# Hi-hi and hi-lo products joined into 512-column matmuls in four projections of an encoder, with transposes moved into neighbouring weight slabs

**Trace summary.** One profiled execution on the slowest core, in us unless ns is written; L12 is line 12 of the kernel. 1 busy time (PEld: TensorE's weight loads), 2 busy tenths in 40 slices (PEclk: granted clock), 3 DMA queues, 4 the chain that ended last, 5 costly groups with the idle time before them and its releaser, 6 DMA issues.

```text
span 1630.6 us, 22692 instructions
## 1 busy us (share of the span) xinstructions
PE 1614.5 (99%) x8505; PEld 1378.7 (85%) x8505; DVE 1264.6 (78%) x1068; ACT 1035.8 (64%) x908; POOL 61.1 (4%) x58
## 2 busy tenths in 40 slices
PE   9999999999999999999999999999999999999997
PEld 7998989998887798888888888888888888888886
DVE  7876655554567764799888888888888888888897
ACT  6443444544356544677777777777777777777775
POOL 1000000000000101100000000000000000000100
PEclk9999999999999999999999999999999999999999
DMA  9644535555554354799999999999979999999993
GB/s 360 211 149 155 173 112 181 181 184 200 160 189 146 130 214 167 286 391 378 380 394 369 378 401 368 371 387 368 382 293 359 389 371 363 398 379 379 389 412 151
DMA packets 226635, 474.72 MB, mean 291 GB/s; under 512 B 8040, under 2 KB 53312, under 8 KB 226576
## 3 DMA queue, kind: packets, MB, share of 16 engines
q1 hardware_dynamic: 222016, 459.05, 77.1%
q0 software_dynamic: 3104, 10.66, 1.8%
q10 hardware_dynamic: 1456, 4.20, 0.6%
HBM read 466.01 MB, written 7.87 MB: 291 GB/s over the span
## 4 chain that ended last, share of the span: by engine, by line
PE 92%; DVE 4%; ACT 1%; issue 1%; DMA 1%; SPq 1%; POOL 0%; POOLq 0%; ACTq 0%; DVEq 0%
PE ps L2452 37%; PE ps L2475 18%; PE ps L1943 15%; PE ps L1909 9%; PE ps L2226 4%; PE ps L1929 3%; DVE w_lo L402 2%; PE ps L2460 1%; PE ps L2119 1%; PE ps L2139 1%; ACT w_hi L398 1%; DMA raw<-in_ev_w_in 1%; PE ps L2252 0%; PE ps L2073 0%; PE ps L2440 0%
## 5 line engine op out<-in xcount | busy, mean ns | idle before, releaser
L402 DVE TENSOR_TENSOR w_lo<-raw,w_hi 128x2048 fp32r<-128x2048 f32 x429 | 977.0, 2290 | 219.3 <-ACT w_hi L398 218.0
L398 ACT ACTIVATE w_hi<-raw 128x2048 fp32r<-128x2048 f32 x429 | 822.0, 1918 | 288.8 <-PE ps L2452 107.4
L2452 PE MATMUL ps<-w_hi,e_hi 128*128 128x512 f32 x896 | 355.2, 396 | 0.9 <-DVE w_lo L402 0.8
L2452 PE MATMUL ps<-w_hi,e_lo 128*128 128x512 f32 x896 | 349.6, 390 | 0.0
L2452 PE MATMUL ps<-w_lo,e_hi 128*128 128x512 f32 x896 | 349.0, 390 | 0.0
L2452 PEld LDWEIGHTS ps<-w_hi,e_hi 128*128 128x128 f32 x896 | 168.4, 188 | 38.2 <-DVE w_lo L402 3.1
L2452 PEld LDWEIGHTS ps<-w_hi,e_lo 128*128 128x128 f32 x896 | 168.2, 188 | 36.0
L2452 PEld LDWEIGHTS ps<-w_lo,e_hi 128*128 128x128 f32 x896 | 168.4, 188 | 33.2
L2475 PE MATMUL ps<-w_hi,at_hi 128*128 128x512 f32 x448 | 175.9, 393 | 0.3 <-DVE w_lo L402 0.3
L2475 PE MATMUL ps<-w_hi,at_lo 128*128 128x512 f32 x448 | 174.5, 389 | 0.0
L2475 PE MATMUL ps<-w_lo,at_hi 128*128 128x512 f32 x448 | 174.5, 389 | 0.0
(11 more groups left out here) (372 smaller groups left out, 1724.7 us busy)
## 6 DMA issues: line engine op xcount, KB each, us to landing
raw<-in_moe_w_up SPq DMA_DIRECT2D x112, 1024.0 KB, 7.4
raw<-in_moe_w_gate SPq DMA_DIRECT2D x110, 1024.0 KB, 7.1
raw<-in_moe_w_down SPq DMA_DIRECT2D x110, 1024.0 KB, 6.9
raw<-in_xa_wkv SPq DMA_DIRECT2D x16, 1024.0 KB, 5.1
raw<-in_ev_w_in SPq DMA_DIRECT2D x12, 1024.0 KB, 11.9
raw<-in_od_w_in SPq DMA_DIRECT2D x12, 1024.0 KB, 5.0
raw<-in_ffd_w_gate SPq DMA_DIRECT2D x11, 1024.0 KB, 5.1
raw<-in_ffd_w_up SPq DMA_DIRECT2D x11, 1024.0 KB, 5.1
```

The lines of the kernel that those rows point to most:

```text
L398: nc.scalar.activation(w_hi[:, n % CUT, :], at_, ACT.Copy).then_inc(hi_cut, 1)
L402: nc.vector.tensor_tensor(w_lo[:, n % CUT, :], place(n, r, behind)[0], w_hi[:, n % CUT, :].bitcast(F32), ALU.subtract).then_inc(lo_cut, 1)
L2452: mm = T.matmul(ps[:, bank, :], s, m, start=(h == 0 and k == 0 and j == 0), stop=(h == 1 and k == 3 and j == 2))
```

**Starting point.**

| what | value |
|---|---|
| time, median of 3 runs | 1632.79 us (1632.74 to 1633.04) |
| the profiled execution's own time | 1632.57 us |
| its span | 1630.6 us |
| granted TensorE clock, mean | 0.997 of full speed |
| TensorE (PE) busy | 1614.5 us, 99% |
| VectorE (DVE) busy | 1264.6 us, 78% |
| ScalarE (ACT) busy | 1035.8 us, 64% |
| chain that ended last: PE | 92% (L1943 15%, L1909 9%, L1929 3%) |
| HBM | 474.72 MB, mean 291 GB/s |

**Reference program.**

```python
def memory_cross_attention(h, mem_n, wq, wkv, wo):
    q = (h @ wq).reshape(B, L, XA_HEADS, XA_HD)
    k, v = split_cols(mem_n @ wkv, (D, D))
    s = jnp.einsum('blhd,bmhd->bhlm', q, k) * (XA_HD ** -0.5)
    p = jax.nn.softmax(s, axis=-1)
    return jnp.einsum('bhlm,bmhd->blhd', p, v).reshape(B, L, D) @ wo

def swiglu(h, w_gate, w_up, w_down):
    return (jax.nn.silu(h @ w_gate) * (h @ w_up)) @ w_down

def reference(...):
    mem_n = rms_norm(mem, mem_norm_g)
    # layer 0
    x = x + even_token_mixer(rms_norm(x, ...), ...)       # short convolution and retention heads
    x = x + memory_cross_attention(rms_norm(x, ...), mem_n, ...)
    x = x + swiglu(rms_norm(x, ...), ...)                 # dense, 2816 wide
    # layer 1
    x = x + diff_attention_mixer(rms_norm(x, ...), ...)
    x = x + memory_cross_attention(rms_norm(x, ...), mem_n, ...)
    x = x + moe_swiglu(rms_norm(x, ...), ...)             # top 2 of 8 experts, 3584 wide
    return rms_norm(x, final_norm_g)
```

**Change tried.** Five things are changed.

1. In `k0`, `q0`, `q1` and `fgu`, `wide_slab` takes the place of `fm_slab`. The high and low parts of the activation now lie in one tensor (`a_hl`, `m_hl`), so one matmul with a standing `w_hi` tile moves 512 columns: high by high into the first 256 columns of a bank and high by low into the last 256. The low weight tile moves 256 columns into the first half. Each k-step has two matmuls instead of three, and a slab takes two PSUM banks instead of one.
2. VectorE empties such a slab with a reduction that adds the two halves (`wide`), where it copied before. In `fgu` the gate too is emptied by VectorE, into SBUF, and ScalarE's silu works in place from there; the up product is reduced to SBUF and then multiplied. The loops over three pairs are written out, and pairs use two sets of four banks.
3. ScalarE's rounding of the next weight slab stands ahead of the silu in its program, and another behind it.
4. The transposes of a normed X (`xa0`, `xa1`, `ffn`, `x1`) stand inside the last memory slab ahead of them (`v0b`, `v1b`, `k1a`, `k1b`), and VectorE's order around them is changed: low parts of X first, the emptying of that slab behind some or all of them. The transposed queries and keys of the retention are copied ahead of the convolution's low part.
5. The last two slabs of the output product in the differential attention (`odo`) are taken a k-tile at a time in a mixed order, with the last transposes between.

The same is done at `m_hl` and `k1b` as at `a_hl` and `k1a`; those hunks are left out.

```diff
@@ -58,12 +58,13 @@
+WIDE = ("k0", "q0", "q1")
 BANKS = {}
 _n = 0
 for _name, _k in STREAM:
     if _name not in ("fgu", "fdn"):
         BANKS[_name] = _n
-        _n += _k
+        _n += 2 * _k if _name in WIDE else _k
@@ -146,8 +147,8 @@
         X = sb("X", [P, 2, D])
-        a_hi = sb("a_hi", [P, KT, 256], F32R)
-        a_lo = sb("a_lo", [P, KT, 256], F32R)
+        a_hl = sb("a_hl", [P, 2, KT, 256], F32R)
+        a_hi, a_lo = a_hl[:, 0, :, :], a_hl[:, 1, :, :]
         ta = sb("ta", [P, 2048])
...
@@ -775,21 +777,20 @@
-            def ff_pair(j, r, f):
-
-                cut_hi(act, g + 2 * j + AHEAD, r)
-                act.wait_ge(slab_used, g + 2 * j + 1 + 6 * r)
-                nc.scalar.activation(f_sig, ps[:, 2 * (j % 3), :], ACT.Silu).then_inc(f_silu, 1)
-                cut_hi(act, g + 2 * j + 1 + AHEAD, r)
+            def ff_pair(f):
+
+                cut_hi(act, g + 2 * f + 1 + AHEAD)
+                act.wait_ge(f_gate, f + 1)
+                nc.scalar.activation(f_sig, f_sig, ACT.Silu).then_inc(f_silu, 1)
+                if f < 10:
+                    cut_hi(act, g + 2 * f + 2 + AHEAD)
                 act.wait_ge(f_mul, f + 1)
-                nc.scalar.activation(f_hi[:, bass.ds(2 * f, 2), :], f_act.rearrange("p (a n) -> p a n", a=2),
+                nc.scalar.activation(f_hi[:, 2 * f:2 * f + 2, :], f_act.rearrange("p (a n) -> p a n", a=2),
                                      ACT.Copy).then_inc(f_rnd, 1)
-            with act.Fori(0, 3) as r:
-                for j in range(3):
-                    ff_pair(j, r, 3 * r + j)
-            for j in range(9, 11):
-                ff_pair(j, 0, j)
+            cut_hi(act, g + AHEAD)
+            for f in range(11):
+                ff_pair(f)
             stage("fdn", 11)
@@ -1107,6 +1108,10 @@
+            def wide(dst, b):
+
+                return V.tensor_reduce(dst, ps[:, b:b + 2, :].rearrange("p o (h n) -> p o n h", h=2), AX.X, ALU.add)
+
             def freed(ins, w):
@@ -1248,12 +1253,12 @@
             stage("evc", 6, {i: conv_event(i) for i in range(6)})
-            dve.wait_ge(conv_hi, 1)
-            V.tensor_tensor(a_lo[:, 0:4, :], ev_u, a_hi[:, 0:4, :].bitcast(F32), ALU.subtract).then_inc(conv_lo, 1)
             for b in range(4):
                 dve.wait_ge(qk_ps, b + 1)
                 dst = (ev_qt if b < 2 else ev_kt)[:, 2 * (b % 2):2 * (b % 2) + 2, :]
                 V.tensor_copy(dst, pair(4 + b)).then_inc(qk_t, 1)
+            dve.wait_ge(conv_hi, 1)
+            V.tensor_tensor(a_lo[:, 0:4, :], ev_u, a_hi[:, 0:4, :].bitcast(F32), ALU.subtract).then_inc(conv_lo, 1)
             def decayed(heads):
@@ -1264,7 +1269,10 @@
                 def f():
-                    freed(V.tensor_copy(dst[:, o:o + 2, :], acc(name, i, 1)), 1)
+                    if name == "k0":
+                        freed(wide(dst[:, o:o + 2, :], (BANKS[name] + 2 * i) % 4), 2)
+                    else:
+                        freed(V.tensor_copy(dst[:, o:o + 2, :], acc(name, i, 1)), 1)
                     if name == "k0":
@@ -1302,12 +1310,14 @@
                 norm(name, X, tat)
-                stage(f"v{i}b", 2, {1: v_event(0, f"v{i}b", xv, 1)})
+                stage(f"v{i}b", 2)
                 turn_lo(name, a_hi, a_lo)
+                dve.wait_ge(slab_used, FIRST[f"v{i}b"] + 2)
+                v_event(0, f"v{i}b", xv, 1)()
                 def q_got(k):
                     dve.wait_ge(slab_used, FIRST[f"q{i}"] + k + 1)
-                    freed(V.tensor_copy(xq[:, 2 * k:2 * k + 2, :], acc(f"q{i}", k, 1)), 1)
+                    freed(wide(xq[:, 2 * k:2 * k + 2, :], (BANKS[f"q{i}"] + 2 * k) % 4), 2)
@@ -1366,26 +1376,30 @@
             norm("ffn", X, tat)
-            stage("k1a", 2, {i: k_event("k1a", i, xa_k1, 2 * i) for i in range(2)})
-            turn_lo("ffn", a_hi, a_lo)
+            stage("k1a", 2, {0: k_event("k1a", 0, xa_k1, 0)})
+            turn_lo("ffn", a_hi, a_lo, tiles=range(5))
+            dve.wait_ge(slab_used, FIRST["k1a"] + 2)
+            k_event("k1a", 1, xa_k1, 2)()
+            turn_lo("ffn", a_hi, a_lo, tiles=range(5, 8))
             g = FIRST["fgu"]
-            def ff_pair(j, r, f):
-                cut_lo(dve, g + 2 * j + AHEAD, r)
-                cut_lo(dve, g + 2 * j + 1 + AHEAD, r)
-                dve.wait_ge(slab_used, g + 2 * j + 2 + 6 * r)
+            def ff_pair(f):
+                b = 4 * (f % 2)
+                cut_lo(dve, g + 2 * f + AHEAD)
+                dve.wait_ge(slab_used, g + 2 * f + 1)
+                wide(f_sig.rearrange("p (a n) -> p a n", a=2), b).then_inc(f_gate, 1)
+                cut_lo(dve, g + 2 * f + 1 + AHEAD)
+                dve.wait_ge(slab_used, g + 2 * f + 2)
+                link(wide(f_act.rearrange("p (a n) -> p a n", a=2), b + 2))
                 dve.wait_ge(f_silu, f + 1)
-                V.tensor_tensor(f_act, ps[:, 2 * (j % 3) + 1, :], f_sig, ALU.mult).then_inc(f_mul, 1)
+                V.tensor_tensor(f_act, f_act, f_sig, ALU.mult).then_inc(f_mul, 1)
                 dve.wait_ge(f_rnd, f + 1)
-                V.tensor_tensor(f_lo[:, bass.ds(2 * f, 2), :], f_act.rearrange("p (a n) -> p a n", a=2),
-                                f_hi[:, bass.ds(2 * f, 2), :].bitcast(F32), ALU.subtract).then_inc(f_low, 1)
+                V.tensor_tensor(f_lo[:, 2 * f:2 * f + 2, :], f_act.rearrange("p (a n) -> p a n", a=2),
+                                f_hi[:, 2 * f:2 * f + 2, :].bitcast(F32), ALU.subtract).then_inc(f_low, 1)
                 dve.wait_ge(f_low, f + 1)
-            with dve.Fori(0, 3) as r:
-                for j in range(3):
-                    ff_pair(j, r, 3 * r + j)
-            for j in range(9, 11):
-                ff_pair(j, 0, j)
+            for f in range(11):
+                ff_pair(f)
...
@@ -1930,11 +1947,13 @@
-            def fm_slab(n, r, bank, hi, lo, base=None):
+            def fm_slab(n, r, bank, hi, lo, base=None, halfway=None):
                 slab_ready(n, r)
                 wh, wl = (shaped(w[:, n % CUT, :], KT) for w in (w_hi, w_lo))
                 for o in range(2):
+                    if o == 1 and halfway is not None:
+                        halfway()
                     for k in range(KT):
@@ -1944,11 +1963,29 @@
-            def gemm_f(name, count, hi, lo, base=None):
+            def wide_slab(n, b, hl, base=None):
+
+                slab_ready(n)
+                wh, wl = (shaped(w[:, n % CUT, :], KT) for w in (w_hi, w_lo))
+                for o in range(2):
+                    for k in range(KT):
+                        if base is not None and o == 0:
+                            pe.wait_ge(t_lo, base + k + 1)
+                        s_hi, s_lo = (w[:, k, o * P:(o + 1) * P] for w in (wh, wl))
+                        for j in (0, 1) if k == 0 else (1, 0):
+                            if j == 0:
+                                mm = T.matmul(pair(b + o), s_hi, hl[:, :, k, :], start=(k == 0), stop=(k == KT - 1),
+                                              skip_group_check=True)
+                            else:
+                                T.matmul(pair(b + o)[:, 0, :], s_lo, hl[:, 0, k, :], start=False, stop=False,
+                                         skip_group_check=True)
+                mm.then_inc(slab_used, 1)
+
+            def gemm_f(name, count, hi, lo, halfway=None):
                 for i in range(count):
                     c = BANKS[name] + i
                     room(name, c + 1)
-                    fm_slab(FIRST[name] + i, 0, c % 4, hi, lo, base if i == 0 else None)
+                    fm_slab(FIRST[name] + i, 0, c % 4, hi, lo, None, halfway if i == count - 1 else None)
@@ -2049,9 +2086,9 @@
-                c = BANKS["k0"] + i
-                room("k0", c + 1)
-                fm_slab(FIRST["k0"] + i, 0, c % 4, m_hi, m_lo)
+                c = BANKS["k0"] + 2 * i
+                room("k0", c + 2)
+                wide_slab(FIRST["k0"] + i, c % 4, m_hl)
@@ -2102,16 +2139,22 @@
                 name = f"xa{i}"
-                gemm_t(f"v{i}b", 1, m_hi, m_lo)
-                turn(name, tat, NORMS[name] + 1)
+                room(f"v{i}b", BANKS[f"v{i}b"] + 2)
+
+                def turn_within(k):
+                    if k == 2:
+                        turn(name, tat, NORMS[name] + 1)
+
+                slab_t(FIRST[f"v{i}b"], BANKS[f"v{i}b"], 0, m_hi, m_lo)
+                slab_t(FIRST[f"v{i}b"] + 1, BANKS[f"v{i}b"], 1, m_hi, m_lo, turn_within)
                 def q_slab(k):
-                    c = BANKS[f"q{i}"] + k
-                    room(f"q{i}", c + 1)
-                    fm_slab(FIRST[f"q{i}"] + k, 0, c % 4, a_hi, a_lo, TURNS[name][0] if k == 0 else None)
+                    c = BANKS[f"q{i}"] + 2 * k
+                    room(f"q{i}", c + 2)
+                    wide_slab(FIRST[f"q{i}"] + k, c % 4, a_hl, TURNS[name][0] if k == 0 else None)
                 def scores(h):
-                    pe.wait_ge(acc_free, BANKS[f"q{i}"] + h + 1)
```

(82 more changed lines are left out.)

**Outcome.** The edit hardly moved the run time (-0.46%).

The kernel takes 1624.6 us after the change (median of 5 runs, 1622.5 to 1627.4) against 1632.77 us before (1632.64 to 1633.04): 8.2 us less by the medians. The estimated ratio is 0.9954, 95% interval 0.9944 to 0.9965; it is not the quotient of the medians. The profiled execution took 1624.72 us, with a span of 1622.6 us.

What follows compares the result with a forecast made beforehand. The prediction took TensorE as the limit wherever the change acts. It summed 7.2 + 2 + 0.5 + 1 = 10.7 us, cut to 10.3 for new waits: 1632.8 - 10.3 = 1622.5 us, range 1618.5 to 1627.

Steps and rivals of the forecast that it cites:

- TensorE is the limit everywhere, and what it saves counts in full: Wherever the change acts: TensorE's matmuls start back to back, 99% of the span, so savings lie on the path.
- A joined step saves 13 ns, so 34 slabs save 7.2 us: k0, queries, gate and up: two joined halves cost 227 instead of 240 ns, 16 k-steps a slab, 7.2 us.
- The forecast's 227 + 120 = 347 ns: Joined slabs: a step of 512 columns was put at 227 ns, one of 256 at 120 ns.
- All the k0 slabs lie on the path, and the earlier copies of the retention's queries and keys add 0.5 us: k0's 4 slabs count in the 7.2 us on the path; query-key transposes no longer wait 0.5 us for the convolution.
- the price on VectorE: Joined slabs need a 1.22 us reduction; a gate-up pair holds VectorE 8.4 of about 11.1 us of TensorE, which fits.
- The 0.4 us that it took off for new waits: No place named: a little taken off the 10.7 us sum for new waits, leaving 10.3 us.
- The transposes' first waits are worth 2 us: Transposes inside memory slabs: the first tile's wait behind them goes, about 0.5 us at each of four places, 2 us.
- The output slabs give back 1 us of 1.4: Last output slabs: their new order should recover some 1 us of 1.4 us of waits.
- The opposing case, a reduction that takes 3 us: VectorE's reduction takes about 3 instead of 1.2 us, adding some 10 us, about 1637 us; slower was given 0.03.

**Why the prediction was right, and where its terms were off.**

The main cause of the 8.2 us is the number of matmuls in the joined slabs. With the 512-column matmul split back into two of 256 columns in 14 of 16 steps, and nothing else changed, the kernel took 1627.93 us against 1623.45 us joined on the same chip, 4.5 us; scaled to all 16 steps that is 5.1 us. The second cause is the place of the transposes: with them put back behind their memory slabs, and VectorE's order around them as before, the experts began 3.0 us later. The output slabs of the differential attention gave 0.6 us by the chains; no run put them back alone.

- *TensorE is the limit everywhere, and what it saves counts in full.* Right for gate and up and the queries, wrong for k0 (below). Gate and up fell from 127.11 to 123.06 us with TensorE busy throughout at the full clock, and the lead at the start of the experts, 8.25 us, arrived at the end as 8.0 us of span.
- *A joined step saves 13 ns, so 34 slabs save 7.2 us.* The mechanism was right, the term too large, in two ways. The step measured 349.6 ns joined and 360.0 ns split, so it saves 10.4 ns. The forecast's 227 + 120 = 347 ns were added up from streams of one width. And 4 of the 34 slabs, those of k0, save nothing on balance. So 30 slabs x 16 x 10.4 ns = 5.0 us.

  Starts in the mixed stream of the kernel after (start us, us):

```profile
300.05 0.40 PE L1977 MATMUL ps<-a_hl,w_hi 128*128 128x512 f32 x1
300.28 0.28 PE L1980 MATMUL ps<-a_hl,w_lo 128*128 128x256 f32 x1
300.39 0.40 PE L1977 MATMUL ps<-a_hl,w_hi 128*128 128x512 f32 x1
300.63 0.28 PE L1980 MATMUL ps<-a_hl,w_lo 128*128 128x256 f32 x1
300.75 0.40 PE L1977 MATMUL ps<-a_hl,w_hi 128*128 128x512 f32 x1
```

  The starts lie some 0.23 to 0.24 us apart after 512 columns and 0.11 to 0.12 after 256; the sum over the stage is 349.6 ns. Why the mixed stream is 2.6 ns a step slower than its parts was not tried.
- *All the k0 slabs lie on the path, and the earlier copies of the retention's queries and keys add 0.5 us.* The first half of this step failed. The first product of values waits for VectorE's decayed scores. VectorE's chain starts behind ScalarE's rounding of a weight slab, which follows other work of ScalarE without a gap, so that faster matmuls in k0 do not bring it forward. VectorE before (start us, us):

```profile
101.74 2.29 DVE L402 TENSOR_TENSOR w_lo<-raw,w_hi 128x2048 fp32r<-128x2048 f32 x1 [1.69 <-ACT w_hi L398]
103.95 0.68 DVE L1267 COPY u<-ps 128x512 f32<-128x512 f32 x1
...
105.73 1.28 DVE L1261 SCALAR_TENSOR_TENSOR ta<-ps,u 128x512 f32<-128x512 f32 x2
```

  and after:

```profile
101.89 2.29 DVE L404 TENSOR_TENSOR w_lo<-raw,w_hi 128x2048 fp32r<-128x2048 f32 x1 [4.08 <-ACT w_hi L400]
104.11 1.22 DVE L1113 TENSOR_REDUCE u<-ps 128x512 f32<-128x1024 f32 x1
...
106.42 1.28 DVE L1266 SCALAR_TENSOR_TENSOR ta<-ps,u 128x512 f32<-128x512 f32 x2
```

  The chain begins 0.15 us later, as the convolution ended 0.16 us later in that execution, and the reduction adds 0.54 us over the copy. TensorE, some 0.6 us ahead by then, sat 0.7 us idle for it. With k0 alone back to three matmuls and a copy, the way from the convolution's last matmul to the slab behind k0 took 34.90 us instead of 35.12 (35.33 before the change); with the matmuls split and the reduction kept it took 35.4. So the rest of the change gave 0.4 us there, which fits the new order of the scores, whose wait of 0.5 us is gone; and the join took half of it back: its matmuls saved 0.3 us, its reduction cost 0.5. That was the price on VectorE which the prediction checked only for the dense stage, by busy time. The 0.4 us that it took off for new waits had no place named.
- *The transposes' first waits are worth 2 us.* Right in kind, too low: 3.0 us when they were put back.
- *The output slabs give back 1 us of 1.4.* The waits fell to 0.7 us; the chain gained 0.62 us.
- *The opposing case, a reduction that takes 3 us.* It did not happen: 1.22 us each.

Together: 5.0 us from the join, 3.0 from the transposes, 0.6 from the output slabs and 0.2 net around k0 are 8.8 us, against a lead of 8.25 us where the experts begin, 8.4 us counted from the end of the convolution. Most of the 0.4 us between lies at the last of the four places, in the second attention. Putting them back cost 0.65, 0.72, 0.66 and 1.01 us by stretches; what the same stretches gained by the change, beyond 10.4 ns for each joined step and the 0.6 us of the output slabs, is 0.63, 0.64, 0.66 and 0.65 us, 2.6 in all. The forecast had 10.3 us. That it came within 2.1 us is in part luck: the join was put 2.2 us too high, and the transposes 0.6 to 1.0 us too low.

**What to carry to other kernels.**

In a stage where TensorE never waits, one wide matmul for two that share a standing tile is worth, for each matmul that it saves, what a matmul with its weight load costs beyond its columns, 10.4 ns here. VectorE can pay for it as long as its chain, not only its busy time, has room. Where a stage hands work back and forth between TensorE and VectorE within one slab, a longer emptying of PSUM can lie on the path: in k0 the same edit cost 0.22 us. Work that begins a wait chain, such as the transposes of a normed X, belongs inside the previous independent slab rather than behind it: 3.0 us here for four places. Which point inside the slab is best was not tried.

**What the runs showed of the hardware that was not expected.**

A matmul in these float32r streams costs more than its columns. At the full granted clock (2.4 GHz) the starts are 120 ns apart with 256 columns (127.11 us for 1056) and 226.7 ns (5.44 us for 24) with 512. So 256 more columns cost 106.7 ns, and some 13 ns of each start remain beside the columns. The Trainium skill, "TensorE: Matmul & The Clock Gate", section "Back-to-back issue gap", gives columns over 2.4 GHz plus 2.5 ns for the isolated gap. By that figure an estimate of the join's saving would be 2.5 ns a step; these runs showed 10.4.

TensorE's clock fits most of the spread between executions. Of twelve executions of the kernel before on one chip, the six with a mean granted clock of 0.998 took 1631.2 to 1631.7 us, and the six with 0.997 took 1632.6 to 1633.1 us. One place where it dips lies behind the router's products of 8 columns, where 22 filler transposes run while the routing is worked out. The stretch in the changed kernel (us, then busy us of PE, PEld, DVE, ACT and POOL with instructions; the third number from the end is the granted clock as a share of full):

```profile
645.00:650.00 5.00, 5.00 (x41) 4.88 (x40) 2.48 (x11) 2.59 (x7) 2.18 (x3) 0.88 0.22 84
650.00:655.00 5.00, 4.95 (x35) 4.74 (x34) 2.78 (x14) 2.77 (x2) 0.00 (x0) 0.77 0.02 3
```

and in the changed kernel with k0 alone back to three matmuls and a copy:

```profile
645.00:650.00 5.00, 5.00 (x47) 4.92 (x46) 2.64 (x11) 2.59 (x7) 2.18 (x3) 1.00 0.17 64
650.00:655.00 5.00, 4.85 (x42) 4.41 (x41) 3.97 (x14) 3.06 (x3) 0.00 (x0) 1.00 0.00 0
```

From the end of the router's products to the first product behind the fillers it took 4.12 us with the dip and 2.53 us without it. In the kernel before, the granted clock was 0.66 from 655 to 660 us. The two levels are 1.2 and 2.4 GHz. The dip shows in five of the eight profiled executions and not in the other three. So differences under 2 us between single runs were read from the chain ahead of this point.
